# Mixer, modulation and routing of the first layer in one block, piped by tile of 128 tokens

**Profile.** How to read it: one execution, slowest core, us unless ns; L and a number is a source line. 1 busy time by engine, 2 the same in 40 slices (tenths; PEclk the granted TensorE clock), 3 DMA queues, 4 the chain that set the end, 5 groups by cost and what they waited for, 6 DMA issues and landing times. The chain is left out here.

```text
span 1937.9 us, 27310 instructions
## 1 busy us (share of the span) xinstructions
PE 1483.5 (77%) x7059; PEld 708.6 (37%) x7060; DVE 891.1 (46%) x1847; ACT 427.4 (22%) x871; POOL 362.7 (19%) x598
## 2 busy tenths in 40 slices
PE   5787896948799777788854998875877778877781
PEld 1222433424344333334322465533433334333330
DVE  1598014545465444445427123724644444444444
ACT  3021212102212222212213202711222222222221
POOL 0100011333122222222210000003322222222210
PEclk9897997979899888889886999988988988899896
DMA  8834563649999999999959300026999999999974
GB/s 340 331 111 168 201 237 123 240 159 375 379 387 378 381 386 383 372 361 374 381 221 398 126 32 22 1 82 266 375 395 400 403 387 377 363 403 393 377 301 159
DMA packets 123620, 559.48 MB, mean 289 GB/s; under 512 B 19568, under 2 KB 20896, under 8 KB 84142
## 3 DMA queue, kind: packets, MB, share of 16 engines
q1 hardware_dynamic: 102518, 517.49, 69.6%
q0 software_dynamic: 19200, 37.90, 5.9%
q10 hardware_dynamic: 1848, 3.43, 0.6%
HBM read 543.44 MB, written 32.10 MB: 297 GB/s over the span
## 5 line engine op out<-in xcount | busy, mean ns | idle before, releaser
L1459 PE MATMUL ps<-W,moe_xT 128*64 128x256 f32 x1984 | 276.5, 427 | 128.8 <-issue 105.7
L1459 PE MATMUL ps<-W,att_qT 128*64 128x256 f32 x1632 | 228.6, 429 | 105.6 <-issue 60.4
L1538 DVE STREAM_TRANSPOSE att_qT<-att_v 32x256 f32<-32x256 f32 x616 | 268.1, 435 | 82.2 <-issue 46.2
L1538 DVE STREAM_TRANSPOSE moe_xT<-moe_xg 32x256 f32<-32x256 f32 x528 | 229.7, 435 | 76.3 <-issue 51.2
L1459 PEld LDWEIGHTS ps<-W,moe_xT 128*64 128x64 f32 x1984 | 149.5, 151 | 257.7 <-issue 213.9
L1459 PEld LDWEIGHTS ps<-W,att_qT 128*64 128x64 f32 x1632 | 123.8, 153 | 211.5 <-issue 176.0
L1556 DVE TENSOR_TENSOR att_tmp<-att_tmp,ps 128x256 f32<-128x256 f32 x64 | 27.0, 421 | 240.1 <-ACT att_tmp L1578 239.9
L1556 DVE TENSOR_TENSOR moe_hf<-moe_sl,ps 128x256 f32<-128x256 f32 x64 | 27.0, 421 | 229.1 <-ACT moe_sl L1578 229.0
L1462 PE MATMUL ps<-W,att_qT 128*128 128x512 f32 x208 | 103.9, 647 | 24.5 <-issue 19.9
L1507 PE MATMUL ps<-W,moe_hfT 128*64 128x512 f32 x496 | 118.7, 600 | 3.0 <-issue 3.0
L616 PE MATMUL ps<-hT,W 128*128 128x512 f32 x192 | 95.7, 645 | 5.0 <-PEq L214 5.0
(11 more groups left out here) (327 smaller groups left out, 1636.4 us busy)
## 6 DMA issues: line engine op xcount, KB each, us to landing
W<-in_moe_w_gate SPq DMA_DIRECT2D x128, 1024.0 KB, 14.8
W<-in_moe_w_up SPq DMA_DIRECT2D x128, 1024.0 KB, 25.3
W<-in_moe_w_down SPq DMA_DIRECT2D x128, 1024.0 KB, 21.3
W<-in_ada_w SPq DMA_DIRECT2D x48, 1024.0 KB, 7.4
W<-y_scratch SPq DMA_DIRECT2D x18, 1024.0 KB, 13.4
W<-in_da_w_qkv SPq DMA_DIRECT2D x6, 2048.0 KB, 9.7
W<-in_cf_w_in SPq DMA_DIRECT2D x3, 2048.0 KB, 23.2
W<-in_cf_w_out SPq DMA_DIRECT2D x1, 4096.0 KB, 13.0
```

Of the source, the lines that this page charges most:

```text
L1459: mm = pe.matmul(up_bank(s)[j * SMALL:(j + 1) * SMALL, :, 0:P], xT[:, s % 2, k, 0:SMALL], up_weights(s, k)[:, :, j * P:(j + 1) * P], start ...
L1538: last = dve.transpose(xT[p * BLK:(p + 1) * BLK, s % 2, :, t * BLK:(t + 1) * BLK], xg[t * BLK:(t + 1) * BLK, s, :].rearrange("t (k p) -> t ...
```

**Starting point.**

- time, median of 3 runs: 1942.55 us (1941.52 to 1942.77)
- the profiled execution's own time: 1939.68 us
- its span: 1937.9 us, 27310 instructions
- busy: PE 1483.5 us (77%), DVE 891.1 (46%), ACT 427.4 (22%), POOL 362.7 (19%)
- granted TensorE clock: 0.89 of full speed

**Reference program.**

```python
for i in range(DEPTH):
    m_lat = jnp.split(c_lat @ ada_w[i] + ada_b[i], 6, axis=-1)
    m_ctx = jnp.split(c_con @ ada_w[i] + ada_b[i], 6, axis=-1)
    hx = rms_norm(x, norm_g[i, 0]) * (1.0 + m_lat[1]) + m_lat[0]
    ...
        yx = conv_fourier_mix(hx, cf_w_in[j], cf_conv_w[j], cf_conv_b[j], cf_ln_g[j], cf_ln_b[j], cf_w_out[j])
    x = x + m_lat[2] * rms_norm(yx, norm_g[i, 1])
    tok = (rms_norm(x, norm_g[i, 2]) * (1.0 + m_lat[4]) + m_lat[3]).reshape(-1, dm)
    ...
    y = moe_ffn(tok, moe_router_w[i], ...)

def conv_fourier_mix(h, w_in, conv_w, conv_b, ln_g, ln_b, w_out):
    u = h @ w_in
    a_val, a_gate, f = jnp.split(u, [CONV_CH, 2 * CONV_CH], axis=-1)
    a = a_val * jax.nn.sigmoid(a_gate)
    a = lax.conv_general_dilated(a, conv_w, ...) + conv_b           # 31 taps, one filter a channel
    mu = jnp.mean(ag, axis=-1, keepdims=True)                       # over groups of 64 channels
    var = jnp.mean(jnp.square(ag - mu), axis=-1, keepdims=True)
    an = ((ag - mu) * lax.rsqrt(var + EPS)).reshape(bn, seq_len, CONV_CH)
    a = jax.nn.silu(an * ln_g + ln_b)
    fr = jnp.fft.fft2(fg, axes=(1, 3), norm='ortho').real           # over tokens and a group's channels
    return jnp.concatenate([a, fr], axis=-1) @ w_out

def moe_ffn(h, router_w, router_b, w_gate, w_up, w_down, sh_gate, sh_up, sh_down):
    scores = jax.nn.sigmoid(h @ router_w)        # then 4 of 8 groups of experts, and 6 of 64 experts a token
    ...
    shared = swiglu(h, sh_gate, sh_up, sh_down)
    return routed + shared
```

**Change tried.** Mixer, modulation and routing of the first layer become one block. For each tile of 128 tokens the residual, the second norm and modulation, the transposes, the logits and the choice of experts are issued behind that tile's output product; TensorE has them between the products of the next tile. The table rows of a tile are written as soon as they are known. The shared expert's up and gate products are made for two tiles at a time (256 columns instead of 512). Group means and variances are asked for one tile of `u` apart more, centring and normalizing of a conv tile move into the taps of the next, and the last tile's mean and variance stand between the Fourier products. Parts of the modulation weights are taken from the third tile of `u` on (from the first before), and parts 34 to 43 rotate over five slots. `xg` is cleared by VectorE at the head of the experts' block.

```diff
-WIDE = 26
+WIDE, LATE = 26, 34
...
-    return i % SLOTS if i < WIDE else SLOTS - 2 + i % 2
+    if i < WIDE:
+        return i % SLOTS
+    return SLOTS - 2 + (i % 2 if i < LATE or i >= LATE + 10 else (i - LATE) % 5)
...
-def mixer(nc, m, io):
+def mixer_and_route(nc, m, io, r):
...
+                    if i == LATE + 2:
+                        sp.wait_ge(u_done, CJ * 3)
+                        router(sp)
+                    if i == NPARTS - 2:
+                        sp.wait_ge(m.part_used, max(n for n in range(NPARTS) if part_slot(n) >= SLOTS) + 1)
+                        shared(sp)
...
+                sp.wait_ge(y_done, TT)
+                sp.wait_ge(m.part_used, NPARTS)
+                for n in range(2):
+                    expert_load(sp, m, io, r, n, n)
+                sp.wait_ge(h_done, TT)
+                sp.wait_ge(logits_done, TT)
+                expert_load(sp, m, io, r, 2, 2)
+                sp.wait_ge(sh_gu, 8)
+                expert_load(sp, m, io, r, SHARED, SHARED, (0, 1))
+                sp.wait_ge(sh_y, TT)
+                expert_load(sp, m, io, r, SHARED, SHARED, (2,))
...
+                def table_rows(t):
+                    pool.wait_ge(row_ready, t + 1)
+                    for k in range(TOPK):
+                        pool.indirect_dma_start(out=m.TAB, out_offset=bass.IndirectOffsetOnAxis(ap=row[:, t, k:k + 1], axis=0), in_=m.val[:, t * TOPK + k, :], in_offset=None,
+                                                bounds_check=ROWS * NE - 1, oob_is_err=False, compute_op=ALU.bypass).then_inc(tabled, 16)
...
+                pool.wait_ge(filled, 16)
+                table_rows(0)
+                publish(NG - 1)
+                for t in range(1, TT):
+                    table_rows(t)
...
-                        if k % 4 == 3:
+                        if k % 4 == 3 and n >= 2:
...
-                    if n >= 3:
-                        if n == 3:
-                            pe.wait_ge(params_done, 1)
-                        if (n - 3) % 2 == 0 and n < 11:
-                            mean((n - 3) // 2)
-                        elif n < 11:
-                            var((n - 4) // 2)
+
+                    if n == 5:
+                        pe.wait_ge(params_done, 1)
+                    if n in (4, 7, 10):
+                        mean((n - 4) // 3)
+                    if n in (5, 8, 11):
+                        var((n - 5) // 3)
 
                 pe.wait_ge(f_done, 4)
-                pe.wait_ge(centred, CJ)
-                pe.wait_ge(std_done, CJ)
+                pe.wait_ge(centred, CJ - 1)
+                pe.wait_ge(std_done, CJ - 1)
...
+                    if g == 1:
+                        mean(CJ - 1)
+                    if g == 3:
+                        var(CJ - 1)
...
+                def turn(t):
+                    pe.wait_ge(h_done, t + 1)
+                    if t:
+                        pe.wait_ge(lt_out, t)
+                        pe.wait_ge(scored, t)
                     if t >= 2:
-                        pe.wait_ge(y_scaled, t - 1)
+                        pe.wait_ge(placed, t - 1)
+                    for k in range(KC):
+                        mm = pe.transpose(m.ps[:, 4 + 2 * (k // 4), (k % 4) * P:(k % 4 + 1) * P], hp[t % 2][:, k * P:(k + 1) * P], m.ident[:])
+                    mm.then_inc(turned, 1)
+
+                def logits(t):
+                    pe.wait_ge(hT_done, t + 1)
+                    for k in range(KC):
+                        mm = pe.matmul(m.ps[0:NE, 4, 0:P], m.rw[:, k, :], m.hT[:, k, t * P:(t + 1) * P], start=(k == 0), stop=(k == KC - 1))
+                    mm.then_inc(logits_done, 1)
+
+                def turn_logits(t):
+                    pe.wait_ge(lt_out, t + 1)
+                    pe.transpose(m.ps[:, 4, P:P + NE], lt, m.ident[0:NE, 0:NE]).then_inc(lt_turned, 1)
+
+                def places(t):
+                    pe.wait_ge(sel_done, t + 1)
+                    if t:
+                        pe.wait_ge(placed, t)
+                    for q in range(t):
+                        pe.matmul(m.ps[:, 6, NE:2 * NE], ones[:], selb[:, q, :], start=(q == 0), stop=False)
+                    pe.matmul(m.ps[:, 6, NE:2 * NE], tri[:], selb[:, t, :], start=(t == 0), stop=True).then_inc(pos_done, 1)
+
+                def output(t, between):
+                    if t >= 2:
+                        pe.wait_ge(x_done, t - 1)
                     for n in range(2):
                         for k in range(KC):
                             mm = pe.matmul(m.ps[:, 2 * (t % 2) + n, :], mixT[:, k, t * P:(t + 1) * P], w_out[:, k, n * 512:n * 512 + 512],
@@ -669,14 +787,71 @@
                                 mm.then_inc(y_done, 1)
                             if k % 4 == 3:
                                 ada(1)
+                            between(n, k)
+
+                def behind(t):
+                    def steps(n, k):
+                        if t and (n, k) == (0, 7):
+                            turn(t - 1)
+                        if t and (n, k) == (1, 3):
+                            pe.wait_ge(m.router_in, 16 * 6)
+                            logits(t - 1)
+                        if t >= 2 and (n, k) == (1, 5):
+                            pe.wait_ge(ones_done, 3)
+                            places(t - 2)
+                        if t and (n, k) == (1, 7):
+                            turn_logits(t - 1)
+                    return steps
+
+                for t in range(TT):
+                    output(t, behind(t))
...
+                pe.wait_ge(x_done, TT - 1)
+                pe.wait_ge(m.sh_in, 48)
+                shared_up(0, 0, 0)
+                shared_up(0, 0, 1)
+                shared_up(0, 1, 0, lambda k: turn(TT - 1) if k == 4 else None)
+                logits(TT - 1)
+                shared_up(0, 1, 1, lambda k: turn_logits(TT - 1) if k == 1 else None)
+                places(TT - 2)
+                pe.wait_ge(x_done, TT)
+                shared_up(1, 0, 0)
+                places(TT - 1)
+                for t in range(TT):
+                    mm = pe.matmul(m.ps[:, 5, 0:NE], ones[:], selb[:, t, :], start=(t == 0), stop=(t == TT - 1))
+                mm.then_inc(count_done, 1)
+                shared_up(1, 0, 1)
+                shared_up(1, 1, 0)
+                shared_up(1, 1, 1)
+                for t in range(TT):
+                    shared_down(t)
+                pe.wait_ge(sh_out, TT)
...
+                    if n in (4, 7, 10):
+                        square((n - 4) // 3)
+                    if n in (5, 8, 11):
+                        std((n - 5) // 3)
+                    if n in (6, 9):
+                        silu((n - 6) // 3)
+                    if n == 5:
+                        raw(1)
+                    if n == 9:
+                        raw(2)
...
+                    act.wait_ge(x_done, t + 1)
+                    act.activation(junk, m.X[:, t, :], ACT.Square, accum_out=m.ssq[:, t:t + 1]).then_inc(x_sq, 1)
+                    act.wait_ge(x_sq, t + 1)
+                    act.activation(std_x[:, t:t + 1], m.ssq[:, t:t + 1], ACT.Sqrt, bias=m.eps[:], scale=1.0 / D).then_inc(x_std, 1)
+                    act.wait_ge(turned, t + 1)
+                    act.activation(m.hT[:, :, t * P:(t + 1) * P].rearrange("p (b k) n -> p b k n", b=2),
+                                   m.ps[:, 4:8, :].rearrange("p (b a) (k n) -> p b a k n", a=2, k=4)[:, :, 0], ACT.Copy).then_inc(hT_done, 1)
+                    act.dma_start(m.H2[t * P:(t + 1) * P, :], hp[t % 2]).then_inc(h_stored[t % 2], 16)
+                    if t == 2:
+                        raw(5)
+                    act.wait_ge(logits_done, t + 1)
                     if t:
-                        x_square(t - 1)
-                x_square(TT - 1)
+                        act.wait_ge(lt_turned, t)
+                    act.activation(lt, m.ps[0:NE, 4, 0:P], ACT.Copy).then_inc(lt_out, 1)
+                    act.wait_ge(lt_turned, t + 1)
+                    act.activation(sc[:, t, :], m.ps[:, 4, P:P + NE], ACT.Sigmoid).then_inc(scored, 1)
+                    if t == 0:
+                        raw(4)
...
+                    conv(j, {10: centre, 22: norm} if j else {})
+                centre(CJ - 1)
...
+                def modulated(t):
+                    dve.wait_ge(x_std, t + 1)
+                    dve.reciprocal(rstd_x[:, t:t + 1], std_x[:, t:t + 1]).then_inc(x_rec, 1)
+                    dve.wait_ge(x_rec, t + 1)
+                    dve.scalar_tensor_tensor(h, m.X[:, t, :], rstd_x[:, t:t + 1], A[:, t // 2, :], ALU.mult, ALU.mult).then_inc(h_scaled, 1)
+                    dve.wait_ge(h_scaled, t + 1)
+                    if t >= 2:
+                        dve.wait_ge(turned, t - 1)
+                        dve.wait_ge(h_stored[t % 2], 16)
+                    dve.tensor_tensor(hp[t % 2].rearrange("t (k p) -> t p k", k=KC), h.rearrange("t (p k) -> t p k", k=KC),
```

(180 more changed lines are left out.)

117 lines of the change are left out of this document (73 added, 44 removed).

**Predicted.** Up to the experts the prediction saw no engine as the bound: steps wait for one another. A 32 us gain up to the table load, less 2 for clearing `xg`, made 30 us: 1913 us, range 1899 to 1930.

**Effect.** New time over old: 0.9766, so faster.

The changed kernel took 1897.12 us (median of 4 runs, 1894.67 to 1898.99) against 1942.66 us of the kernel before (median of 4 runs, 1941.52 to 1945.42). The ratio is 0.9766, 95% interval 0.9752 to 0.9780: 45.5 us faster. The forecast was 1913 us; its range began at 1899.

A forecast was written before the change was run, and what follows sets the result against it.

The forecast's parts named there:

- The last convolution starts perhaps 5 us earlier, with four modulation parts out of its way: In the mixer: the last conv tile's first tap, at 157.69 us before, comes perhaps 5 us earlier without four modulation parts.
- While VectorE convolves, TensorE is half idle: In the mixer before the change: TensorE is half idle during VectorE's convolutions; Fourier products begin only after the last normalizing (196.54 us).
- The Fourier products can start about 12 us behind the first tap of the last convolution: In the mixer: Fourier products need only the third tile's average, so can start about 12 us behind that tap.
- The Fourier products take some 45 us: In the mixer on TensorE: Fourier products last some 45 us and end near 207 us.
- The last mean, variance and normalizing add 8 us behind the Fourier products: Ahead of the output product: these add some 8 us, so it starts near 215 us, 27 us earlier.
- The output phase grows from 67 to 95 us: Output products: parts at 1.06 us each, transposes and logits 12, waits 10 more; ends near 310, nothing of 27 us left.
- 58 us from there to the table's load: Output phase to experts' table load: last tile's chain some 30, shared expert's last product 14, barrier 3; about 58 after 90.
- Clearing `xg` by VectorE gives 2 us back: At the experts' head: clearing `xg` by VectorE may lose 2 us of the gain.
- The shift passes on whole: At the experts, which stream their weights: any shift of their start is passed on whole to the time.
- Slower, if each tile stops TensorE over 20 us: Output phase: per-tile chains and late parts stop TensorE over 20 us per tile, tail 90: 1950 us; slower had chance 0.04.

**Why the forecast of 1913 us was wrong, and what made the kernel faster.**

The kernel got 45.5 us faster (1942.66 to 1897.12 us, ratio 0.9766, interval 0.9752 to 0.9780). The forecast said faster by 30 us, to 1913, range 1899 to 1930. The direction and the mechanism held (the Fourier products move beside the last convolution, the output phase grows, the tail behind it shrinks); the time fell 2 us under the range because the gain ahead of the output product was sized too small: 27 us forecast, 43.6 us measured, and most of what was missed is the start of the last convolution (5 us earlier forecast, 14.2 us measured).

**Main cause.** The order inside the mixer, not the merged block. In the kernel before, TensorE reached each mean over conv groups while VectorE was still convolving that tile: four waits, 28.6 us together. Behind the last one stood two more tiles of `u` and both Fourier products, whose data need nothing of it:

```profile
182.00 2.04 PE L596 MATMUL ps<-mix_mixT,mix_gmean 128*128 128x512 f32 x2 [7.22 <-DVE mix_mixT L794]
183.84 5.26 PE L616 MATMUL ps<-hT,W 128*128 128x512 f32 x8
...
204.76 1.99 PE L644 MATMUL ps<-mix_fch,mix_fT 128*128 128x256 f32 x8
```

With the first three means asked for one, two and three tiles of `u` later, and the last between the Fourier products, these waits are 0.5 us, and the first output product is at 198.30 instead of 241.92 us. The old kernel with only this order and the later modulation parts took 1902.6 us, 38.5 us less than before; the merged, piped block without them took 1934.77 us, 6.3 us less than before. Small loads of biases were also moved earlier on ScalarE; both of these kernels have that, and it was not measured alone. With only the means put back in the changed kernel it took 1923.3 us (26 more), with only the parts put back 1915.2 us (18 more). With both put back (the kernel of 1934.77 us) it was 38 us more, so the two overlap by some 7 us.

The Trainium skill ("TensorE: Matmul & The Clock Gate", "Step-by-step: what each phase is for") says that TensorE pulls only weight loads ahead, and that matmuls stay in program order. By that rule a mean which waits holds every product behind it, ready or not; the trace agrees: in the old kernel the next tile of `u` began only at 183.84 us, behind a mean that had waited 7.22 us, though its weights came with those of the two tiles ahead of it.

**Step by step.**

- *The last convolution starts perhaps 5 us earlier, with four modulation parts out of its way.* Wrong; this is the step that cost most. It started 14.2 us earlier (143.45 after 157.69 us). The 5 us are about the parts' own products, four times 1.06 us. But the first of them had held TensorE 5.5 us for its load, as this row of the kernel before shows, and the products after it ran slower:

```profile
51.03 1.94 PE L188 MATMUL ps<-W,cS 128*32 128x512 f32 x8 [5.50 <-DMA W<-in_ada_w]
52.90 4.25 PE L616 MATMUL ps<-hT,W 128*128 128x512 f32 x8
57.09 1.07 PE L188 MATMUL ps<-W,cS 128*32 128x512 f32 x8
```

  The first convolution began at 56.06 instead of 66.91 us, 10.9 us earlier, and with only the parts put back it was 10.4 us late again; of the other 3.4 us, 2.2 are VectorE's one wait for a mean between its convolutions, and 0.7 the centring of the third tile, which now comes behind the last convolution's first tap:

```profile
95.80 0.69 DVE L803 TENSOR_TENSOR mix_mixT<-mix_mixT,ps 128x512 f32<-128x512 f32 x1 [2.23 <-PE ps L596]
```

- *While VectorE convolves, TensorE is half idle.* Wrong: from 67.64 to 182.00 us of the kernel before it was busy 85.8 of 114.4 us, and the 28.6 us that it stood are the four waits at means. The sum did not price these waits.
- *The Fourier products can start about 12 us behind the first tap of the last convolution.* Right: 11.6 us (155.04 less 143.45).
- *The Fourier products take some 45 us*, read from the last normalizing (196.54 us) to the output product. Wrong: they began only at 204.76 us, after the second of two `f` tiles, and took 37 us, 6.9 of them a wait for a copy on ScalarE. In the changed kernel they take 37.5 us with the last mean and variance in them (2.2 us). The sum itself had 42 us, since 45 us from the start that it gives end at 210 us and not at the 207 that it goes on with.
- *The last mean, variance and normalizing add 8 us behind the Fourier products.* The mean and the variance fell between these products, and only the wait for the normalizing stood behind them, 5.8 us. All steps so far together: output product at 198.30, forecast 215. That is 16.7 us, 9.2 of them from the convolution's start and some 7 from the Fourier products and the normalizing, and more than the whole miss of 15.9 us.
- *The output phase grows from 67 to 95 us.* 91.8 us (198.30 to 290.13, where the shared expert's first product starts). TensorE waits at the transposes of the first three tiles 0.5, 3.2 and 2.6 us, where the forecast put 10 in all, and the transposes take 1.1 to 1.3 us each, where it put 1.97.
- *58 us from there to the table's load.* 61.5 us: the down product took 13.9 us and the way from its end to the load 3.8, much as forecast (14 and 3), the last tile's chain beside the up products 43.8 us (290.13 to 333.93) where 41 were left. Both together: 153 us in the sum, 153.3 measured. The piping was sized right, and by that sum it is worth little (157.5 us before): it hides the tile chains of three tiles behind products, but lays transposes, logits and waits between them, and the fourth tile's chain and the shared expert still stand at the end.
- *Clearing `xg` by VectorE gives 2 us back.* Right: the gain is 47.8 us at the table load and 46.0 at the first expert product, and in the old kernel with only the new mixer order the way from that load to that product took 13.9 us, as before, against 15.7. The clearing by VectorE is at the block's head:

```profile
351.50 3.47 DVE L1830 MEMSET att_v<- 128x4096 f32 x1 [8.71 <-PEq L98]
```

- *The shift passes on whole.* Right: 46.0 us at the first expert product, 45.5 us in the time.
- *Slower, if each tile stops TensorE over 20 us.* It did not: the longest stop in a tile was 3.2 us.

**What to carry to other kernels.**

Where one engine runs several streams in a fixed order, look first at its waits for results that nothing close behind them needs: moving four such requests later by one to three tiles was worth more here (26 us) than merging three blocks and piping them by tile (6 us). Price a moved instruction by the wait in front of it as well as by its own duration: with the stream of modulation products begun two tiles sooner, which put four products of 1.06 us ahead of the output product, the kernel took 18 us more, and TensorE's waits for the loads of that stream were 13.2 us instead of 1.8. And work taken out of a phase in which the engine then waits for others gives little back (1 us of 4).

**What the runs showed of the hardware that was not expected.**

After the waits of 5 to 9 us at the means TensorE's products ran at about half their speed at first, so that the means cost more than their waits. In the stretch from 120 to 160 us the granted clock was 0.80 before, between the two levels of 2.4 and 1.2 GHz, and 1.00 after (columns: PE, PEld, DVE, ACT and POOL busy, clock, DMA share, GB/s). Of the kernel before:

```profile
120.00:160.00 40.00, 29.78 (x87) 10.73 (x87) 38.65 (x45) 8.49 (x10) 5.25 (x6) 0.80 0.17 59
```

and of the changed kernel:

```profile
120.00:160.00 40.00, 37.96 (x139) 14.30 (x137) 38.58 (x48) 13.08 (x18) 5.47 (x6) 1.00 0.57 209
```

A mean of two records took 2.04 us behind a wait of 8.77 us, and 1.12 us where the products ran on; all products of `u` together took 95.7 us before and 89.1 us after. Behind that wait of 8.77 us the clock was at the lower of the two levels, 1.2 GHz, for the mean and for the first products of `u`:

```profile
152.60:154.40 1.80, 1.79 (x2) 0.81 (x3) 1.80 (x1) 0.00 (x0) 0.00 (x0) 0.50 0.00 0
154.40:156.50 2.10, 2.10 (x4) 1.01 (x3) 2.07 (x3) 0.02 (x1) 0.00 (x0) 0.51 0.00 0
```

The other surprise was a copy that waited behind other work of its own engine. In the kernel before, ScalarE copied a modulation row at 204.90 us. It then waited for GpSimd, which had the row until 208.34 us, issued eight small loads of biases and gains (208.37 to 211.00 us), and took the last conv tile's SiLU with its table. Only then, at 213.02 us, came the copies that the Fourier products needed, and TensorE waited 6.9 us:

```profile
211.00 1.28 ACT L683 ACT_TABLE_LOAD   x1 [5.41 <-issue]
212.30 0.81 ACT L683 ACTIVATE mix_mixT<-mix_mixT,mix_pcol 128x512 f32<-128x512 f32 x1
213.02 1.06 ACT L749 ACTIVATE mix_P<-ps 128x512 f32<-128x512 f32 x2
...
213.65 3.78 PE L644 MATMUL ps<-mix_fch,mix_fT 128*128 128x256 f32 x8 [6.89 <-ACT mix_P L749]
```

So the loads themselves are 2.6 us of these 8 us. In the changed kernel the wait at this place is still 3.9 us, now behind a SiLU that waits 4.3 us for VectorE.
